# Rising feed-forward products of the token stream by Strassen's seven products, and the exponentials ahead of the copies in attention

**Trace summary.** The page is one execution under the profiler, slowest core; times in us unless marked ns, Lnnn a source line. Parts: engine busy times, 40 slices in busy tenths (PEclk is TensorE's granted clock), DMA queues, the critical chain, the costliest instruction groups (busy, mean ns, idle before and its releaser), DMA issues.

```text
span 3575.0 us, 38218 instructions
## 1 busy us (share of the span) xinstructions
PE 3337.4 (93%) x16028; PEld 1889.0 (53%) x16028; DVE 1186.3 (33%) x2735; ACT 618.2 (17%) x1480; POOL 150.2 (4%) x187
## 2 busy tenths in 40 slices
PE   7997879999999999789999999998889999999998
PEld 3544656844444455564444444563356566656655
DVE  2325674743440021582110022467332212121211
ACT  2203642101000011462000021252110000000001
POOL 1100000000000010000000010032100000000000
PEclk9998999999999999899999999999989999999999
DMA  8421003753551122111221121101279999999997
GB/s 340 177 102 60 1 1 118 280 221 137 216 210 71 59 106 90 40 37 47 85 80 71 71 84 51 62 24 48 78 292 427 427 427 427 427 427 427 427 427 314
DMA packets 49659, 662.70 MB, mean 185 GB/s; under 512 B 6064, under 2 KB 6603, under 8 KB 9617
## 3 DMA queue, kind: packets, MB, share of 16 engines
q1 hardware_dynamic: 46960, 653.14, 45.3%
q0 software_dynamic: 2528, 7.13, 0.7%
HBM read 658.14 MB, written 2.10 MB: 185 GB/s over the span
## 4 chain that ended last, share of the span: by engine, by line
PE 79%; DMA 9%; DVE 8%; ACT 3%; issue 2%; POOL 0%; SPq 0%; DVEq 0%; POOLq 0%; ACTq 0%
PE psum L130 75%; PE psum L133 4%; DMA slab<-in_w_up 3%; ACT region L136 2%; DVE stats L152 2%; DMA region<-in_w_up 1%; DMA hT<-in_w_up 1%; DVE region L139 1%; DMA region<-in_w_down 1%; DMA slab<-in_w_mod 1%; DMA slab<-in_w_down 1%; DVE region L149 1%; DMA slab<-in_w_gate 1%; DMA hT<-in_w_gate 1%; DVE psum L139 1%
## 5 line engine op out<-in xcount | busy, mean ns | idle before, releaser
L130 PE MATMUL psum<-slab,region 128*64 128x256 f32 (+1 forms) x3744 | 854.5, 458 | 27.8 <-DMA slab<-in_w_down 14.5
L130 PE MATMUL psum<-hT,slab 128*128 128x512 f32 (+1 forms) x1956 | 746.7, 542 | 8.2 <-DVE hT L139 7.8
L130 PEld LDWEIGHTS psum<-slab,region 128*64 128x64 f32 (+1 forms) x3744 | 428.0, 156 | 436.9 <-issue 327.4
L130 PEld LDWEIGHTS psum<-hT,slab 128*128 128x128 f32 x1956 | 371.8, 192 | 362.1 <-issue 336.9
L130 PE MATMUL psum<-slab,hT 128*128 128x512 f32 (+2 forms) x1408 | 556.8, 552 | 1.0 <-DVE hT L146 1.0
L136 ACT ACTIVATE region<-psum 128x512 f32<-128x512 f32 (+2 forms) x408 | 164.8, 427 | 1646.3 <-PE psum L130 1329.2
L130 PE MATMUL psum<-region 128*64 128x256 f32 (+8 forms) x2532 | 362.7, 394 | 81.5 <-ACT region L136 65.4
L130 PEld LDWEIGHTS psum<-slab,hT 128*128 128x128 f32 x1408 | 262.2, 193 | 267.5 <-issue 262.6
L130 PEld LDWEIGHTS psum<-region 64*128 64x128 f32 (+3 forms) x2532 | 245.4, 167 | 175.1 <-ACT region L136 79.4
L133 PE MATMUL psum<-ident,region 128*128 128x128 f32 x1176 | 188.3, 292 | 18.8 <-DVE region L149 11.4
L139 DVE TENSOR_TENSOR region<-region 128x512 f32<-128x512 f32 (+7 forms) x187 | 89.7, 505 | 340.3 <-ACT region L136 338.6
(11 more groups left out here) (222 smaller groups left out, 2340.7 us busy)
## 6 DMA issues: line engine op xcount, KB each, us to landing
slab<-in_w_gate SPq DMA_DIRECT2D x38, 2048.0 KB, 29.2
slab<-in_w_down SPq DMA_DIRECT2D x37, 2048.0 KB, 28.3
slab<-in_w_up SPq DMA_DIRECT2D x35, 2048.0 KB, 26.7
slab<-in_w_mod SPq DMA_DIRECT2D x24, 2048.0 KB, 10.2
slab<-in_w_mlp_in SPq DMA_DIRECT2D x24, 2048.0 KB, 7.9
slab<-in_w_mlp_out SPq DMA_DIRECT2D x24, 2048.0 KB, 7.7
slab<-in_w_in SPq DMA_DIRECT2D x21, 2048.0 KB, 7.9
region<-in_w_up SPq DMA_DIRECT2D x20, 2048.0 KB, 24.4
```

Of the source, the lines that this page charges most:

```text
L130: return self.real.matmul(out, lhsT, rhs, start=start, stop=stop) if self.real else Dry()
```

**Starting point.**

| | before |
|---|---|
| time, median of 3 runs | 3576.72 us (3576.56 to 3579.1) |
| profiled execution, own time | 3576.9 us |
| its span | 3575.0 us |
| TensorE busy (matmul) | 3337.4 us, 93% |
| VectorE busy | 1186.3 us, 33% |
| ScalarE busy | 618.2 us, 17% |
| GpSimd busy | 150.2 us, 4% |
| chain that ended last | PE 79%, DMA 9%, DVE 8%, ACT 3%, issue 2% |
| mean granted TensorE clock | 0.976 |

**Computes.**

```python
# per layer, x: 512 tokens x 1024, w_mlp_in: 1024 x 4096, w_mlp_out: 4096 x 1024
h = modulate(rms_norm(x), shift, scale)
u = relu(h @ w_mlp_in) ** 2              # "up"
x = x + gate * rms_norm(u @ w_mlp_out)   # "down"
# attention: softmax(q k^T) v over the context and the tokens (sinks, windows, biases in some heads)
```

**Patch.** The hidden features are taken in 16 units of 256 features. Features and tokens are split in halves, the contraction (1024) in halves, and each unit is computed by the Winograd form of Strassen's seven products, each 128 features x 512 contraction x 256 tokens, in place of eight. VectorE makes four sums of token blocks (128x1024) once a layer, and four sums of weight blocks (128x512) for each unit, one unit ahead; it joins the products by five additions (128x256) from PSUM. ScalarE copies two products out and now takes relu and square; GpSimd makes two additions of 128x256 a unit. The side work of L0x stays, one modulation slab a unit. The context stream keeps its form. In attention ScalarE does a step's exponentials before the copies of transposed probabilities, not after. The scratch of the context's "down" moves from `y` to `y2`.

```diff
 def side_sums(k, m, n, v):
-    return k.y[:, 3, 0:SLAB_N] if (v if m < 2 else n % 2) else k.mod_sums[:, :]
+    if not (v if m < 2 else n % 2):
+        return k.mod_sums[:, :]
+    return k.junk[:, SLAB_N:] if (m, n) in ((1, 11), *((2, i) for i in range(MOD_SLABS))) else k.y[:, 3, 0:SLAB_N]
...
+UNITS = FF // (2 * P)
+HC = DC // 2
+class Split:
+    def __init__(self, k, tag):
+        self.k, self.stage, self.uT = k, (tag, "up"), first_uT(k)
+        self.T2, self.T3, self.T4 = (k.y[:, i, :].rearrange("p (c t) -> p c t", t=HALF) for i in range(3))
+        self.B11, self.T1 = k.hT[:, 0:HC, 0:HALF], k.hT[:, 0:HC, HALF:]
+        self.B21, self.B22 = k.hT[:, HC:, 0:HALF], k.hT[:, HC:, HALF:]
+        rest = k.carve(18432, 4 * SLAB_N)
+        self.buffers = [[rest[:, 512:1024], rest[:, 1024:1536], rest[:, 1536:]],
+                        [k.y[:, 3, 0:512], k.y[:, 3, 512:], rest[:, 0:512]]]
+    def blocks(self, u):
+        slab, v = self.k.slab((self.stage, u // 2)), u % 2
+        first, second = slice(v * P, (v + 1) * P), slice(HALF + v * P, HALF + (v + 1) * P)
+        return slab[:, 0:HC, first], slab[:, HC:, first], slab[:, 0:HC, second], slab[:, HC:, second]
+    def sums(self, u):
+        return [b.rearrange("p (c f) -> p c f", f=P) for b in self.buffers[u % 2]]
+    def factors(self, u, i):
+        A11, A12, S3, A22 = self.blocks(u)
+        S1, S2, S4 = self.sums(u)
+        return ((A11, self.B11), (A12, self.B21), (S4, self.B22), (A22, self.T4), (S1, self.T1), (S2, self.T2),
+                (S3, self.T3))[i - 1]
+    def hidden(self, u, i):
+        return self.uT[:, self.block(u, i), :]
+    def block(self, u, i):
+        return u // 2 * 4 + u % 2 + 2 * i
+    def second(self, u):
+        return self.k.junk[:, u % 2 * HALF:(u % 2 + 1) * HALF]
...
+def unit_side(tag, u):
+    return side_steps(tag, u // 2)[u % 2:u % 2 + 1] if 0 <= u < UNITS else []
+def pe_split_up(pe, k, tag):
+    sp = Split(k, tag)
+    for u in range(UNITS):
+        pe.wait_ge(*k.ev("slab", (sp.stage, u // 2)))
+        for i in (1, 2, 5, 6, 3, 7, 4):
+            pe_bank(pe, k, (sp.stage, u, i))
+            if i == 5:
+                pe.wait_ge(*k.ev("weight_sums", tag, u))
+            if i in (5, 6, 4):
+                pe.wait_ge(*k.ev("token_sums", tag, {5: 1, 6: 2, 4: 4}[i]))
+            left, right = sp.factors(u, i)
+            for c in range(HC):
+                if u == 0 and i < 3:
+                    pe.wait_ge(*k.ev("modulated", (tag, 2), c + HC * (i - 1)))
+                mm = pe.matmul(split_psum(k, sp, u, i), left[:, c, :], right[:, c, :], c == 0, c == HC - 1)
+            mm.then_inc(*pe.done("split", tag, u, i))
+        if u % 2:
+            k.ev.same(("slab_read", (sp.stage, u // 2)), "split", tag, u, 4)
+        for m, n in unit_side(tag, u - 1):
+            pe_side_columns(pe, k, m, n)
+def act_split_up(act, k, tag):
+    sp = Split(k, tag)
+    def out(u, i, dst):
+        act.wait_ge(*k.ev("split", tag, u, i))
+        act.activation(dst, split_psum(k, sp, u, i), ACT.Copy).then_inc(*act.done("split_out", tag, u, i))
+        k.ev.same(("freed", (sp.stage, u, i)), "split_out", tag, u, i)
+    def squared(u, i, ready):
+        rows, j = sp.hidden(u, i), sp.block(u, i)
+        for event in ready:
+            act.wait_ge(*event)
+        act.activation(rows, rows, ACT.Relu).then_inc(*act.done("relu", sp.stage, j))
+        act.wait_ge(*k.ev("relu", sp.stage, j))
+        act.activation(rows, rows, ACT.Square).then_inc(*act.done("hidden", sp.stage, j))
+    for u in range(UNITS):
+        out(u, 1, sp.hidden(u, 0)[:, 0:HALF])
+        if u > 0:
+            squared(u - 1, 0, [k.ev("split_sum", tag, u - 1, 3)])
+            squared(u - 1, 1, [k.ev("split_sum", tag, u - 1, 4), k.ev("split_last", tag, u - 1)])
+        out(u, 5, sp.hidden(u, 1)[:, HALF:])
+    squared(UNITS - 1, 0, [k.ev("split_sum", tag, UNITS - 1, 3)])
+    squared(UNITS - 1, 1, [k.ev("split_sum", tag, UNITS - 1, 4), k.ev("split_last", tag, UNITS - 1)])
+def pool_split_up(pool, k, tag):
+    sp = Split(k, tag)
+    for u in range(UNITS):
+        fifth = sp.hidden(u, 1)[:, HALF:]
+        pool.wait_ge(*k.ev("split_sum", tag, u, 6))
+        pool.wait_ge(*k.ev("split_out", tag, u, 5))
+        pool.tensor_tensor(sp.hidden(u, 0)[:, HALF:], sp.second(u), fifth, ALU.add).then_inc(
+            *pool.done("split_fourth", tag, u))
+        pool.wait_ge(*k.ev("split_fourth", tag, u))
+        pool.wait_ge(*k.ev("split_sum", tag, u, 7))
+        pool.tensor_tensor(fifth, sp.hidden(u, 1)[:, 0:HALF], fifth, ALU.add).then_inc(*pool.done("split_last", tag, u))
+def dve_token_sums(dve, k, tag):
+    sp = Split(k, tag)
+    for c in range(DC):
+        dve.wait_ge(*k.ev("modulated", (tag, 2), c))
+    for i, (out, a, b) in ((3, (sp.T3, sp.B22, sp.T1)), (1, (sp.T1, sp.T1, sp.B11)), (2, (sp.T2, sp.B22, sp.T1)),
+                           (4, (sp.T4, sp.B21, sp.T2))):
+        dve.tensor_tensor(out, a, b, ALU.subtract).then_inc(*dve.done("token_sums", tag, i))
+        dve.wait_ge(*k.ev("token_sums", tag, i))
+def dve_weight_sums(dve, k, tag, u):
+    sp = Split(k, tag)
+    A11, A12, A21, A22 = sp.blocks(u)
+    S1, S2, S4 = sp.sums(u)
+    dve.wait_ge(*k.ev("slab", (sp.stage, u // 2)))
+    if u >= 2:
+        dve.wait_ge(*k.ev("split", tag, u - 2, 7))
+    dve.tensor_tensor(S1, A21, A22, ALU.add).then_inc(*dve.step())
+    dve.wait_ge(*dve.stepped())
+    dve.tensor_tensor(S2, S1, A11, ALU.subtract).then_inc(*dve.step())
+    dve.tensor_tensor(A21, A11, A21, ALU.subtract).then_inc(*dve.step())
+    dve.wait_ge(*dve.stepped())
+    dve.tensor_tensor(S4, A12, S2, ALU.subtract).then_inc(*dve.done("weight_sums", tag, u))
+def dve_split_up(dve, k, tag):
+    sp = Split(k, tag)
+    def added(u, i, out, other, event):
+        dve.wait_ge(*k.ev("split", tag, u, i))
+        dve.wait_ge(*event)
+        dve.tensor_tensor(out, split_psum(k, sp, u, i), other, ALU.add).then_inc(*dve.done("split_sum", tag, u, i))
+        k.ev.same(("freed", (sp.stage, u, i)), "split_sum", tag, u, i)
+    def last_sum(u):
+        low = sp.hidden(u, 1)[:, 0:HALF]
+        added(u, 4, low, low, k.ev("split_last", tag, u))
+    for u in range(UNITS):
+        if u > 0:
+            last_sum(u - 1)
+        if u + 1 < UNITS:
+            dve_weight_sums(dve, k, tag, u + 1)
+        for m, n in unit_side(tag, u - 2):
+            dve_mod_columns(dve, k, m, n)
+        for m, n in unit_side(tag, u):
+            dve_side_sums(dve, k, m, n)
+        first, fourth, second = sp.hidden(u, 0)[:, 0:HALF], sp.hidden(u, 0)[:, HALF:], sp.second(u)
+        if u >= 2:
+            dve.wait_ge(*k.ev("split_fourth", tag, u - 2))
+            dve.wait_ge(*k.ev("split_sum", tag, u - 2, 7))
+        added(u, 6, second, first, k.ev("split_out", tag, u, 1))
+        dve.wait_ge(*k.ev("split_sum", tag, u, 6))
+        added(u, 2, first, first, k.ev("split_out", tag, u, 1))
+        added(u, 3, fourth, fourth, k.ev("split_fourth", tag, u))
+        added(u, 7, sp.hidden(u, 1)[:, 0:HALF], second, k.ev("split_out", tag, u, 5))
+    last_sum(UNITS - 1)
@@ -1236,9 +1426,6 @@
         act.wait_ge(*event)
     for step in range(n_pairs + 3):
         moving = 2 <= step < n_pairs + 2
-        if moving:
-            for g in pairs[step - 2].moved():
-                copy_low(act, k, hd, tag, step - 2, pairs[step - 2], g)
         if step < n_pairs:
             i, p = step, pairs[step]
             for g in range(2):
@@ -1252,6 +1439,9 @@
                     k.ev.same(("freed", ("attention", tag, 2 * g + b)), "probs", tag, i, g)
                 if p.sinks[g] is not None:
                     act.activation(st[:, 3:4], p.sinks[g][0], ACT.Exp, bias=st[:, 1:2]).then_inc(*act.done("sink", tag, i, g))
+        if moving:
+            for g in pairs[step - 2].moved():
+                copy_low(act, k, hd, tag, step - 2, pairs[step - 2], g)
         if moving and pairs[step - 2].S > 512:
             i, p = step - 2, pairs[step - 2]
             w = (p.S - 512) * len(p.moved())
...
-    pe_mlp_up(pe, k, "L0x", T_X)
+    pe_split_up(pe, k, "L0x")
...
-    pe_mlp_up(pe, k, "L1x", T_X)
+    pe_split_up(pe, k, "L1x")
...
-    act_mlp(act, k, "L0x", T_X)
+    act_split_up(act, k, "L0x")
...
-    act_mlp(act, k, "L1x", T_X)
+    act_split_up(act, k, "L1x")
...
-def dve_mlp_down(dve, k, tag, tiles, x, then):
+def dve_mlp_down(dve, k, tag, tiles, x, then, m):
...
-    dve_residual(dve, k, (tag, "down"), (tag, "g2"), tiles, k.y, x, then, after_first)
+        if tag == "L0c":
+            dve_weight_sums(dve, k, "L0x", 0)
+    dve_residual(dve, k, (tag, "down"), (tag, "g2"), tiles, m, x, then, after_first)
...
-    dve_mlp_down(dve, k, "L0c", TT_C, k.cx, none)
+    dve_token_sums(dve, k, "L0x")
+    dve_mlp_down(dve, k, "L0c", TT_C, k.cx, none, y2)
     copy_row(dve, k, ("L0x", "g2"), 1, [k.ev("gated", ("L0c", "down"), 1, TT_C - 1)])
     for t in range(TT_C):
```

(44 more changed lines are left out.)

**Estimate beforehand.** TensorE was taken to bound both up stages; 3577 us less 40 us net from the up stages (50 saved, less stalls) and 16 us from attention gave about 3521 us, range 3498 to 3552.

**Outcome.** Change in run time: -1.5%.

| | before | after |
|---|---|---|
| time, median | 3576.88 us (3576.56 to 3579.1) | 3524.32 us (3522.96 to 3526.25) |
| span of the profiled execution | 3575.0 us | 3521.0 us |
| TensorE busy (matmul) | 3337.4 us | 3286.0 us |
| VectorE busy | 1186.3 us | 1301.5 us |
| ScalarE, GpSimd busy | 618.2, 150.2 us | 673.2, 196.9 us |

The ratio is 0.9852 (95% interval 0.9835 to 0.9869): 52.6 us faster, forecast 56.

A forecast was written before the change was run, and what follows sets the result against it.

The forecast's parts named there:

- Columns: Both up stages: 896 instructions of 256 columns for 512 of 512, 222 to 196 us, saving 25 us a layer.
- VectorE's load: L0x up stage: 4.9 us of sums and additions a unit plus 6 us side work fit under TensorE's 12.3 us.
- the slower outcome: VectorE and its GpSimd waits pace L0x at 17 us a unit, later copies delay attention's values: about 3600 us, chance 0.04.
- Stalls in the first layer: L0x up stage: two VectorE waits for GpSimd's additions in each unit leave little spare; 4 us allowed.
- most units: L0x up stage: most units add a modulation slab, 8 operations at up to 0.75 us, 6 us more on VectorE.
- The stop before the second layer's up stage: Before L1x's first product: gate columns stand behind four token sums, so TensorE stands still some 5.5 us.
- Attention: Attention: exponentials ahead of copies save 0.3 to 0.5 us in 48 wide or windowed steps, about -16 us.

**Why the prediction was right, and where its steps were off.**

The time, forecast at 3521 us, came out at 3524.32 us. The main cause is the one eighth of TensorE's columns that seven products leave out: with the products changed and attention left as it was, the kernel took 41.0 us less, and with the seventh product of each unit made twice, so that there were eight again beside all the new sums, it took 54.5 us more than after, of 55 us put in. The second cause is the order in attention: alone it gave 13.6 us. That the total came so near is in part luck: the columns gave 3 us more than forecast, and the stops at the two up stages cost some 4 us more.

- **Columns.** The forecast took 25 us a layer off, 222 us less 196 us, from 0.44 us an instruction of 512 columns and 0.219 us for 256. Its sum doesn't follow from its prices: 512 instructions at 0.44 us are 225 us, and 29 us would come off. From start to start it is (1892.45 - 1672.71)/512 = 0.429 us over the second layer's whole up stage before, and 3.45/16 = 0.2155 us for two products on end after, so the two forms stream a column at one pace and the products save 26.6 us a layer: 219.7 us against 896 x 0.2155 = 193.1 us. The Trainium skill, "FP8 and Floating Point Precision", section "TensorE Precision Notes", says that true fp32 takes four passes through the array; an estimate from it, four passes of 512 columns at 2.4 GHz, is 853 ns, and the two instructions of a matmul here take 858 ns, so the trace agrees.
- **VectorE's load.** The forecast said 11 us of VectorE work a unit fit under the 12.3 us of products and about 1 us of side columns that TensorE needs in the first layer. They do: there VectorE is busy 10.91 of 13.30 us in a window in which TensorE has no gap, and a unit takes 13.0 us (870.44 to 883.42), not the 17 us of the slower outcome that it named.
- **Stalls in the first layer.** The forecast allowed 4 us and blamed VectorE's two waits for GpSimd in every unit. The size was near by luck, 3.35 us of waiting and 1.8 us of slow matmuls behind it, but the cause was another: the first unit's modulation slab serves two vectors, 16 multiply-adds or 11 us, not 6, and it stood ahead of the additions that free the banks. With only those sums behind the additions the wait was gone and the kernel took 3517.36 us, while the waits for GpSimd stayed. Each of them costs VectorE 0.45 or 0.97 us, and the eight banks are taken in turn, so that TensorE did not run into them. The step that failed is taking every unit as "most units"; the code gives the first one double.
- **The stop before the second layer's up stage.** The forecast had 5.5 us, from four sums of token blocks ahead of the gate columns; it was 6.30 us of idle time, of which the kernel before had 0.54 us, and the work behind it ran slow, which the forecast left out: 8 transposes in 1.94 us and 16 matmul instructions in 4.40 us, where the kernel with the gate columns ahead of the token sums shows 1.06 and 3.62 us. That kernel took 3519.14 us, 5.2 us less than after, 7.2 us of it seen in that stretch. Doubling 0.70 us for the sums over 1024 elements was a little high: they took 1.22 to 1.23 us. The Trainium skill, "VectorE: DVE Perf Modes", section "The TRN2 errata", has the formula (N+151)/0.96 ns for an fp32 addition of two tensors, and 691 ns at 512; the estimate from it at 1024 is 1224 ns. The rows agree at both sizes (1.22 and 0.68 to 0.69 us).
- **Attention.** The sum was right by luck (16 us forecast, 15.5 us in the trace of after, 13.6 us in the run with the order alone), its parts were not. The forecast spread 0.3 to 0.5 us over 48 wide or windowed steps. Of the 16 wide steps of the first layer's plain heads 14 gained 0.74 us each (5.35 to 4.61 us), 10.4 us, and the two ahead of them, which ran at a granted clock of 0.68 and 0.76 before, 2.3 us each; the 16 differential steps gained 0.03 us each (4.82 to 4.79 us) and the windowed steps of the second layer nothing. In a plain wide step two copies of 1.25 us together stood ahead of the exponentials and the extreme was ready before they ended (the exponential starts 0.99 us after the first reduction now, 1.73 us before); TensorE's 0.86 us of idle time was then all there was to win. In a windowed step VectorE adds two masks before the extreme, which comes only when the copies have ended too, so that nothing is won. In a differential step there is one copy of 0.60 us, and the scores wait 0.90 us for ScalarE after as they waited 0.98 us before. The step that failed is counting every step by the length of the copies, and not by whether the extreme comes before they end.

The account of the traces: 53.2 us saved by columns and 15.5 us by the order, less 5.8 us (6.30 less 0.54) and 3.35 us of waiting, about 3.5 us of matmuls at the lower clock behind the two waits and 1.1 us at the end of the first layer's up stage, where TensorE waits 1.31 us for ScalarE (its relu and square of the last unit stand ahead of the next stage's chunks) and waited 0.17 us before: 55.0 us, against 54.0 us of span.

**What to carry to other kernels.**

Where TensorE streams columns without a gap, as here, a level of Strassen's products can give its full eighth, as long as the engines that make the sums finish a unit in less time than TensorE. The first and last units are to be looked at one by one: here all the loss lay at the two ends of a stage and none in the steady run. To know whether new work on other engines is hidden, put the saved work back and keep the new work; if the time returns in full, nothing else sets the pace. Moving an operation ahead of another on an engine gains only where its input is already there: compare the time at which its releaser ends with the end of what stood ahead of it, for every kind of step by itself.

**What the runs showed of the hardware.**

A short wait can cost TensorE more than its length. In after, windows around the 6.30 us of idle time (behind the window, its length and the five engines' busy times stands the granted clock):

```profile
1642.70:1645.50 2.80, 2.73 (x11) 2.58 (x12) 0.76 (x2) 0.60 (x1) 0.00 (x0) 0.50 0.03 6
1645.50:1648.00 2.50, 2.50 (x12) 2.18 (x11) 2.43 (x4) 0.38 (x1) 0.00 (x0) 0.89 0.00 0
```

The granted clock was 0.50 behind the wait, the 1.2 GHz level, and 0.89 on average over the 2.5 us that follow, on its way back to 2.4 GHz. Behind the 3.35 us wait in the first layer it was 0.59 on average over the next 2.8 us, and 8 matmul instructions took 3.37 us where 1.89 us is the rule in that stage. A wait of 1.63 us at the same place, in the kernel with the seventh product made twice, left the clock at 1.00 (830 to 843.6 us). The Trainium skill, "TensorE: Matmul & The Clock Gate", section "The HAM clock gate", names the same two levels.

Halving the columns of an fp32 matmul left its pace per column unchanged (0.429 us for 512, 0.2155 us for 256). The weight load, 0.19 us in the rows, is still shorter than that; that this is the reason was not tested.
